# Hand-placed banks, earlier evictions and moved sums in a two-layer hybrid diffusion backbone

## What was changed

The first parts get their banks from a list by chunk in place of 0 to 3 each time, and the ring of banks behind them has another order. The evictions of the first chunk come ahead of more of the scaling: `glu` ahead of `total` and `diag`, `root` behind the evictions and two further shifts, both gate-up products ahead of `total`. The wait for the last tile of `act` stands at the last K tile of the first output tile, by chunk, in place of all three chunks ahead of the down-projection. The sums of group B's second and third chunks move from the end of the in-projection into the out-projection, and in the tail `total`, `diag` and scaling of B's first chunk come ahead of the four `back`, and `diag` and scaling of A's third chunk directly behind them.

```diff
--- before.py
+++ after.py
@@ -443,12 +443,12 @@
 
             pend = {"stats": [], "tag": None}
 
-            def first_part(l, which, four, keys, empties):
+            def first_part(l, which, four, keys, empties, banks):
 
                 got = [weights(u) for u in four]
                 tag = pend["tag"]
                 for c, (t0, W) in enumerate(CH):
-                    bs = [bank(by(c)) for by in empties]
+                    bs = [take(b, by(c)) for b, by in zip(banks[c], empties)]
                     for kt in range(16):
                         if c == 1 and kt == 8 and tag is not None:
                             spread(tag, 2, RB[2], ("hmul2", tag, 2))
@@ -571,8 +571,9 @@
                            [lambda c: ("xa", l, 0, c), lambda c: ("ya", l, 0, c),
                             lambda c: ("v", l, 0, c), lambda c: ("g", l, 0, c)],
                            [lambda c: ("xpad", l, 0, c), lambda c: ("gelu", l, 0, c),
-                            lambda c: ("glu", l, 0, c), lambda c: ("glut", l, 0, c)])
-                ring["of"], ring["n"] = [0, 1, 2, 3, 4, 5, 6], 4
+                            lambda c: ("glu", l, 0, c), lambda c: ("glut", l, 0, c)],
+                           [(0, 1, 2, 3), (0, 1, 4, 3), (0, 5, 2, 3)])
+                ring["of"], ring["n"] = [1, 4, 6, 0, 3, 5, 2], 0
                 pair(1)
                 for n in range(8):
                     if n == 7:
@@ -633,11 +634,6 @@
                                        pvw[:, k, :], start=(k == 0), stop=(k == 3))
                     ins.then_inc(*T.up("mm", "P", l, t, 2))
                 T.also("unit", i)
-                for c in (1, 2):
-                    for t in range(4):
-                        stat_b(l, c, t)
-                for c in (1, 2):
-                    stat_done("B%d" % l, c)
 
             def stat_b(l, c, t):
                 stat("B%d" % l, c, t, lambda tb: sqB[c % 2][:, t, tb * 128:(tb + 1) * 128])
@@ -651,6 +647,12 @@
                 for c, (t0, W) in enumerate(CH):
                     bs = [bank(("xres", l, 6, ft, c)) for ft in range(4)]
                     for i, kt in enumerate(korder):
+                        if (c, i) == (0, 8):
+                            for c2 in (1, 2):
+                                for t in range(4):
+                                    stat_b(l, c2, t)
+                            for c2 in (1, 2):
+                                stat_done("B%d" % l, c2)
                         if (c, i) in roots:
                             g, c2, b2 = roots[(c, i)]
                             spread(g + str(l), c2, b2, ("mn", l, g, 7 if g == "A" else 3, c2))
@@ -718,8 +720,9 @@
                            [lambda c: ("gu", l, 0, 0, c), lambda c: ("gu", l, 0, 1, c),
                             lambda c: ("gu", l, 1, 0, c), lambda c: ("gu", l, 1, 1, c)],
                            [lambda c: ("ff", l, 0, c), lambda c: ("act", l, 0, c),
-                            lambda c: ("ff", l, 1, c), lambda c: ("act", l, 1, c)])
-                ring["of"], ring["n"] = [0, 1, 2, 3, 4, 5, 6], 4
+                            lambda c: ("ff", l, 1, c), lambda c: ("act", l, 1, c)],
+                           [(0, 1, 2, 3), (0, 4, 2, 1), (3, 5, 0, 2)])
+                ring["of"], ring["n"] = [4, 1, 6, 3, 0, 5, 2], 0
                 for q in range(6):
                     nk = QS[q]
                     for t in range(Q0[q], Q0[q] + nk):
@@ -733,8 +736,6 @@
                             for m_ in fmods[("gu", t)]:
                                 mod_tile(*m_)
                     last = Q0[q] + nk - 1
-                    for c in range(3):
-                        e.wait_ge(*T.to("act", l, last, c))
                     nr = 8 if q < 5 else 5 if l == 0 else 2
                     for r in range(nr):
                         unit, i = weights(("dn", l, q, r))
@@ -745,6 +746,8 @@
                                 b = bank(("xres", l, q, ft, c))
                                 bk[("out", l, q, ft, c)] = b
                                 for kt in range(nk):
+                                    if r == 0 and f == 0 and kt == nk - 1:
+                                        e.wait_ge(*T.to("act", l, last, c))
                                     ins = e.matmul(ps[:, b, 0:W], bv[:, kt, f * 128:(f + 1) * 128],
                                                    actb[:, kt, t0:t0 + W], start=(kt == 0), stop=(kt == nk - 1))
                                 ins.then_inc(*T.up("mm", "out", l, q, ft, c))
@@ -931,10 +934,11 @@
                 if l == 0:
                     shift(l, 0, 0, range(16))
                 shift(l, 0, 1, range(4))
+                first_evict(l, 0)
+                shift(l, 0, 1, range(4, 6))
                 if l == 1:
                     root("n1", 2, D)
-                first_evict(l, 0)
-                shift(l, 0, 1, range(4, 16))
+                shift(l, 0, 1, range(6, 16))
                 shift(l, 0, 2, range(4))
                 first_evict(l, 1)
                 shift(l, 0, 2, range(4, 16))
@@ -1057,7 +1061,6 @@
                         x_squares(tag, l, 6, [ft], c)
                 window(tag, l, 6, [13, 14, 15], l, 1)
                 shift(l, 1, 1, range(4))
-                root(tag, 2, D)
                 order = [(t, c) for c in range(3) for t in range(2)]
                 order += [(t, c) for t in range(2, NHT) for c in range(3)]
                 for i, (t, c) in enumerate(order):
@@ -1067,7 +1070,9 @@
                     e.wait_ge(*T.to("gu", l, t, 0, c))
                     act(th[:, i % 4, 0:W], ps[:, bk[("gu", l, t, 0, c)], 0:W], AF.Silu, "ff", "ff", l, t, c)
                     if i == 1:
-                        shift(l, 1, 1, range(4, 16))
+                        shift(l, 1, 1, range(4, 6))
+                        root("f%d" % l, 2, D)
+                        shift(l, 1, 1, range(6, 16))
                         shift(l, 1, 2, range(4))
                     if i == 3:
                         shift(l, 1, 2, range(4, 16))
@@ -1327,12 +1332,13 @@
                 if l == 0:
                     scale_x(l, 0, 0, range(16))
                 scale_x(l, 0, 1, range(4))
+                glu(l, 0, 0)
                 if l == 1:
                     total("n1", 2, 2)
-                glu(l, 0, 0)
+                scale_x(l, 0, 1, range(4, 8))
                 if l == 1:
                     diag("n1", 2)
-                scale_x(l, 0, 1, range(4, 16))
+                scale_x(l, 0, 1, range(8, 16))
                 scale_x(l, 0, 2, range(4))
                 glu(l, 0, 1)
                 scale_x(l, 0, 2, range(4, 16))
@@ -1393,15 +1399,15 @@
                 for c in range(2):
                     diag("A%d" % l, c)
                     scale_m(l, "A", c, range(8))
-                for ft in range(4):
-                    back(l, ft)
                 total("B%d" % l, 0, 0)
                 diag("B%d" % l, 0)
                 scale_m(l, "B", 0, range(4))
+                for ft in range(4):
+                    back(l, ft)
+                diag("A%d" % l, 2)
+                scale_m(l, "A", 2, range(8))
                 total("B%d" % l, 1, 2)
                 total("B%d" % l, 2, 2)
-                diag("A%d" % l, 2)
-                scale_m(l, "A", 2, range(8))
                 diag("B%d" % l, 1)
                 res(l, 0)
                 scale_m(l, "B", 1, range(4))
@@ -1515,7 +1521,6 @@
                     back(l, ft)
                 window(l, 6, "f%d" % l, [13, 14, 15], l, 1)
                 scale_x(l, 1, 1, range(4))
-                total("f%d" % l, 2, 2)
                 order = [(t, c) for c in range(3) for t in range(2)]
                 order += [(t, c) for t in range(2, NHT) for c in range(3)]
 
@@ -1531,9 +1536,11 @@
                        ALU.mult, "act", "act", l, t, c)
 
                 gate_up(0)
+                gate_up(1)
+                total("f%d" % l, 2, 2)
+                scale_x(l, 1, 1, range(4, 8))
                 diag("f%d" % l, 2)
-                gate_up(1)
-                scale_x(l, 1, 1, range(4, 16))
+                scale_x(l, 1, 1, range(8, 16))
                 scale_x(l, 1, 2, range(4))
                 gate_up(2)
                 gate_up(3)
```

## The program it belongs to

```python
def _layer(x, mod, h0, ...):
    shift1, scale1, gate1, shift2, scale2, gate2 = [mod[:, i][:, None, :] for i in range(N_MOD)]
    h = _rmsnorm(x, norm_mix) * (1 + scale1) + shift1
    u = h @ w_in                                            # 2048 -> 3584
    xa, ya, xb, xc = jnp.split(u, [D_A, 2 * D_A, 2 * D_A + D_B], axis=-1)
    xa = _dwconv(xa, conv_a_w, conv_a_b, 2, 1)
    ha, h_last = _rg_lru(xa.astype(jnp.float32), h0, lru_wa, lru_ba, lru_wx, lru_bx, lru_lam)
    out_a = (ha * jax.nn.gelu(ya.astype(jnp.float32))).astype(x.dtype)
    out_b = _fourier(xb).astype(x.dtype)
    out_c = _conformer_conv(xc, conv_c_w, conv_c_b, ln_c_g, ln_c_b)   # v * sigmoid(g), conv, LN, silu
    g_a, g_b, g_c = jnp.split(out_norm, [D_A, D_A + D_B])
    m = jnp.concatenate([_rmsnorm(out_a, g_a), _rmsnorm(out_b, g_b), _rmsnorm(out_c, g_c)], axis=-1)
    x = x + gate1 * (m @ w_out)                             # 2048 -> 2048
    h = _rmsnorm(x, norm_ffn) * (1 + scale2) + shift2
    g_, up = jnp.split(h @ w_gu, 2, axis=-1)                # 2048 -> 2 * 5632
    x = x + gate2 * ((jax.nn.silu(g_) * up) @ w_down)       # 5632 -> 2048
    return x, h_last
```

## Baseline

| | before |
|---|---|
| time, median of 3 runs | 3873.42 us (3810.04 to 4077.62) |
| profiled execution, its time | 3812.29 us |
| profiled execution, span of the slowest core | 3810.7 us (all cores 3794.4 to 3810.7) |
| mean granted TensorE clock, by core | 0.967 to 0.969 |
| PE busy | 3452.6 us (91%) |
| PEld busy | 1904.0 us (50%) |
| DVE busy | 1355.8 us (36%) |
| ACT busy | 907.2 us (24%) |
| POOL busy | 311.8 us (8%) |
| share of the chain that ended last | PE 81%, DVE 6%, ACT 4%, issue 3%, DMA 3% |

### Its profile

The page is one execution under the profiler, slowest core; times in us unless marked ns, Lnnn a source line. Parts: engine busy times, 40 slices in busy tenths (PEclk is TensorE's granted clock), DMA queues, the critical chain, the costliest instruction groups (busy, mean ns, idle before and its releaser), DMA issues.

```text
span 3810.7 us, 56913 instructions; the slowest of 8 cores (3794.4 to 3810.7 us)
## 1 busy us (share of the span) xinstructions
PE 3452.6 (91%) x22244; PEld 1904.0 (50%) x22244; DVE 1355.8 (36%) x1931; ACT 907.2 (24%) x1439; POOL 311.8 (8%) x593
## 2 busy tenths in 40 slices
PE   0489978989999999999998987898999999999997
PEld 0245534545555555555554543454555555555554
DVE  2266565341313131213036756524131222221216
ACT  0556762140000000000025767414000000000002
POOL 2011100001111111111100000000000000000000
PEclk9999978999999999999999998899999999999999
DMA  9778753728666666665672223352433333333333
GB/s 210 128 116 127 112 98 80 161 45 149 109 114 110 117 106 117 107 115 96 120 169 59 59 41 72 77 132 41 78 67 61 67 61 67 62 67 59 62 61 119
DMA packets 119107, 363.93 MB, mean 96 GB/s; under 512 B 16192, under 2 KB 31296, under 8 KB 118848
## 3 DMA queue, kind: packets, MB, share of 16 engines
q0 software_dynamic: 84816, 301.38, 46.9%
q1 hardware_dynamic: 34032, 58.90, 5.0%
HBM read 634.93 MB, written 21.05 MB: 172 GB/s over the span
## 4 chain that ended last, share of the span: by engine, by line
PE 81%; DVE 6%; ACT 4%; issue 3%; DMA 3%; another core or an unknown queue 2%; SPq 1%; DVEq 0%; POOL 0%; ACTq 0%; POOLq 0%
PE ps L440 49%; PE ps L748 18%; PE ps L458 3%; PE ps L699 3%; PE ps L661 2%; DVE sb_x L1084 2%; PE ps L399 2%; DMA sb_hb<-ws 1%; ACT sb_x L791 1%; PE ps L490 1%; ACT sb_x L790 1%; DMA sb_wr<-ws 1%; DVE sb_x L1200 1%; PE ps L433 1%
## 5 line engine op out<-in xcount | busy, mean ns | idle before, releaser
L440 PE MATMUL ps<-sb_hb,sb_wr 128*128 128x512 bf16 (+1 forms) x10368 | 1912.6, 347 | 10.6 <-DMA sb_wr<-ws 6.4
L440 PEld LDWEIGHTS ps<-sb_hb,sb_wr 128*128 128x128 bf16 x10368 | 1016.4, 98 | 890.3 <-issue 53.6
L748 PE MATMUL ps<-sb_m,sb_wr 128*128 128x512 bf16 (+1 forms) x3792 | 688.4, 343 | 6.0 <-DVE sb_m L1095 5.4
L1084 DVE SCALAR_TENSOR_TENSOR sb_x<-ps,sb_modv,sb_x 128x512 f32<-128x512 f32 (+1 forms) x672 | 442.6, 661 | 576.6 <-PE ps L748 351.0
L1095 DVE TENSOR_TENSOR sb_m<-sb_m,ps 128x512 bf16<-128x512 f32 (+2 forms) x276 | 162.9, 593 | 1361.2 <-PE ps L440 1343.4
L790 ACT ACTIVATE sb_m<-ps 128x512 f32<-128x512 f32 (+1 forms) x282 | 146.6, 526 | 2006.3 <-PE ps L440 1986.7
L748 PEld LDWEIGHTS ps<-sb_m,sb_wr 128*128 128x128 bf16 x3792 | 368.7, 98 | 319.9 <-issue 7.8
L1664 POOL DMA_DIRECT2D sb_wr<-ws x532 | 282.0, 535 | 3000.8 <-PE ps L440 1143.7
L797 ACT ACTIVATE sb_hb<-sb_x 128x512 bf16<-128x512 f32 (+1 forms) x240 | 126.0, 553 | 499.9 <-DVE sb_x L1084 336.3
L458 PE MATMUL ps<-sb_hb,sb_wr 128*128 128x512 bf16 (+1 forms) x768 | 159.2, 372 | 41.6 <-DVE sb_m L1224 19.9
L440 PE MATMUL ps<-sb_m,sb_wr 128*128 128x512 bf16 (+1 forms) x864 | 161.4, 347 | 4.5 <-DMA sb_wr<-ws 4.5
(11 more groups left out here) (101 smaller groups left out, 1564.8 us busy)
## 6 DMA issues: line engine op xcount, KB each, us to landing
sb_wr<-ws POOLq DMA_DIRECT2D x532, 512.0 KB, 7.0
sb_x<-xT SPq DMA_DIRECT2D x32, 640.0 KB, 16.0
sb_x<-xs SPq DMA_DIRECT2D x16, 640.0 KB, 5.0
sb_wr<-pstr POOLq DMA_DIRECT2D x18, 512.0 KB, 7.0
xs<-sb_x SPq DMA_DIRECT2D x32, 256.0 KB, 4.5
yT<-sb_x SPq DMA_DIRECT2D x32, 256.0 KB, 2.1
sb_hb<-ws POOLq DMA_DIRECT2D x10, 512.0 KB, 64.9
sb_m<-ws POOLq DMA_DIRECT2D x10, 512.0 KB, 103.5
```

The source lines that it names most:

```text
L440: ins = e.matmul(ps[:, b, 0:W], bv[:, kt, :], src[:, kt, t0:t0 + W], start=(kt == 0), stop=(kt == 15))
L748: ins = e.matmul(ps[:, b, 0:W], bv[:, kt, f * 128:(f + 1) * 128], actb[:, kt, t0:t0 + W], start=(kt == 0), stop=(kt == nk - 1))
L1084: return e.scalar_tensor_tensor(out=out, in0=in0, scalar=scalar, in1=in1, op0=op0, op1=op1).then_inc(*T.up(*key))
```

## A guess before measuring

TensorE, busy 91% of the span, was taken as the bound; 8 us (first parts) + 5 (act wait) + 1 (out-projection), some 14 to 15 us, led from 3812.3 to 3798 us, range 3782 to 3868.

## Measured

About level: a run takes 0.45% less time than it did.

The changed kernel is slightly faster: the ratio of its time to that of before is 0.9955, 95% interval 0.9938 to 0.9972. The profiled execution took 3796.6 us against 3812.3; the six runs of the changed kernel range from 3792.86 to 4238.72 us.

The account below looks back on a forecast made before the run.

Parts of the forecast that it names:

- first parts: Start of both layers' in-projections and FFNs, two chunk borders each: shorter TensorE waits for VectorE's products, 8 us in all.
- act wait: Ahead of the down-projection: TensorE's 5.4 us wait for act's last tile goes away behind earlier K tiles, 5 us.
- out-projection: Matmuls start some 6 us sooner, but layer 0 wins nothing; layer 1 wins about 1 us.
- TensorE is the bound: Whole kernel: TensorE is busy 91% of the span, so only waits in front of its matmuls can be won.
- In-projections: At layer 0's first chunk border TensorE resumes 2.9 us sooner and fewer matmuls are slow, about 4 us per layer.
- The second border: Second chunk border of the in-projection: returns nothing, as scaling follows the same products and paces the 256-token chunk.
- FFN first parts: Start of each FFN: only the second gate-up product leaves the path, about 1 to 1.5 us a layer.
- The moved root: Layer 1's in-projection and both FFNs: root behind an eviction adds 1.28 us table loads, taking back about half that FFN gain.
- Layer 1's out-projection: Out-projection of layer 1: no position adds stand there, so it wins about 1 us.

## Afterwards

### Why the prediction was right, and where it missed

The prediction said 3798 us against 3812.3 for the profiled execution, 0.4% less, and within 2%. The measured ratio is 0.9955, and the profiled execution took 3796.6 us. The main cause of the gain is the free bank in the first parts for the tile whose old bank VectorE's product empties: with the lists of banks alone the four first parts took 181.4 us together, against 192.4 before and 183.2 in the changed kernel. The second cause is the act wait, TensorE's wait for the last gate-up product in front of each down-projection: with it put back, the two FFN stretches took 8.9 us longer than in the changed kernel. The sum came out nearer than its terms, and that is luck: predicted were 8 us for the first parts, 5 for the act wait and 1 for the out-projection; measured were 9.2, 7.1 in the FFN stretches, a loss of 1.5, and 2.5 us in stages that the prediction did not name.

- *TensorE is the bound, so only waits can be won.* Right. It is busy 91% of the span before and after, and what was traced to a place lies in front of a matmul or in the clock behind a wait.
- *In-projections: TensorE resumes 2.9 us sooner at the first border, and fewer of the next matmuls are slow, some 4 us a layer.* Right: the wait in layer 0 fell from 5.40 to 2.70 us, the 64 matmuls behind it from 16.00 to 14.13 us, and the first parts by 4.0 and 3.6 us. These matmuls are slow at the lower clock level behind an idle stretch: 427 ns from one start to the next against 216, at a granted clock of 0.50 over the first 10 of the 64 before, and at 1.00 throughout in the changed kernel. The Trainium skill, "TensorE: Matmul & The Clock Gate" (What's actually happening), has two levels of the clock, 1.2 and 2.4 GHz, and activity releasing the lower one; by that rule, the trace agrees, since the two spacings stand almost 2 to 1.
- *The second border returns nothing.* Right. In layer 0, from the end of the second chunk's matmuls to the start of the first part's last matmul, 12.5 us pass before (199.5 to 212.0 us) and after (195.0 to 207.5), although TensorE starts sooner behind the border: the last chunk goes at the pace of scaling and shift.
- *FFN first parts: only one product leaves the path, 1 to 1.5 us a layer ahead of the cost of the added table loads.* Right in size, 0.7 and 0.9 us with that cost in them. In layer 1 the parts of it moved more: the first wait fell from 6.1 to 3.16 us and the 32 matmuls behind it from 8.59 to 7.07, while 64 matmuls ahead of it went from 14.14 to 15.66 us at the clock and the second wait grew from 1.76 us to 2.8.
- *The moved root costs table loads of 1.28 us.* The mechanism is right, and it should have led to a doubt about moving it: with the root left ahead and the same banks, layer 1's in-projection took 47.0 us in place of 47.7 and the four first parts together 181.4 in place of 183.2. The added loads stand between the evictions of the next border, and the wait there went from 1.43 to 3.52 us. The Trainium skill, "ScalarE: Activation LUTs" (What ACT_TABLE_LOAD costs), gives about 1283 ns for the load and about 1380 ns more for a drain at each switch. The load is 1.28 us in these rows too, but one such load in the changed kernel starts at 2010.60 us, 0.02 us after the eviction in front of it ends (2009.98 + 0.60), and the eviction behind it starts at 2011.89, 0.01 us after the load ends, so no drain is to be seen there, and the measurement decides.
- *The act wait gives 5 us, from the 5.4 us of idle time of its six waits in layer 1's FFN.* The mechanism is right and the size too small. With the wait alone moved, the layer 1 stretch fell by 6.2 us and the layer 0 stretch by 2.1. The idle time left out a part of each wait: from the start of the matmul in front to the start of the one behind, the six waits take 7.0 us before and 0.7 in the changed kernel in layer 1, and 1.3 us more before than in the changed kernel in layer 0, where the prediction saw none. The clock at the end of the FFN does the rest. In layer 0, of the eight cores four had 24 slow matmuls there before and none after, some 0.8 us of the mean. In layer 1 it went the other way: none before, all eight after, 1.7 us each, so the change kept 4.6 of the 6.2 us. The act wait is not the cause of that: slow matmuls appear there with the moved evictions and roots of the first parts.
- *Out-projection: the matmuls start 6 us sooner, then TensorE waits about 5 us for A's third diagonal, and layer 0 wins nothing.* The start and the wait are right, and this is where a gain was lost. The first matmul of the out-projection came 13.2 us behind the Fourier group's last, in place of 19.6; the wait is 5.28 us. What the prediction put at nothing is the clock behind it: on one core the 32 matmuls there took 9.50 us in place of 7.07 at a granted clock of 0.73. From the last matmul of the Fourier group to the end of the first four tiles, layer 0 took 69.1 us in place of 67.2, so it lost 1.9 in the mean. With the same wait of 5.28 us six cores lost about 3 us, and two, on which the clock was back sooner behind the waits, won 1.9 (65.3 us). With the moved sums and the reordered tail alone in the kernel before, the time stayed the same (ratio 1.000). With the diagonal moved in front of the four position adds that stretch took 64.1 us, on every core.
- *Layer 1's out-projection wins 1 us.* Its matmuls start 1.1 us sooner (13.1 us in place of 14.2), but of that 0.4 us is left at the end of the stretch (61.3 to 60.9).

What stays open: 2.5 of the 17.3 us lie in stages whose work the change leaves as it was, nearly all of them in layer 0's out-projection behind its first four tiles (125.2 to 122.7 us), where single cores of one execution differ by up to 7 us. These were not isolated. Nor is it known why the order in the first parts decides at the end of layer 1's FFN whether the matmuls there are slow.

### What to carry to other kernels

When matmuls of a new group wait for evictions, look at which engine frees which bank last: giving the slowest one a spare bank won 11.0 us in four stages, and reordering the evictions around it won nothing more there: it shortened the wait at one border (3.83 to 2.62 us) and lengthened it at the next (1.43 to 3.52), where a function of another table had brought a table load between the evictions. When work is moved out of one wait, follow the engine that it is moved on to the next thing TensorE wants from it: four adds of 1.22 us had only changed the wait that they stood in, and one line more made the difference. A wait costs its own length and the slow matmuls behind it, here 1.5 to 2.4 us on top of 5 to 6 us. Compare from start to start: six idle gaps of 0.9 us were worth 6.3 us, not 5.4.

### What the runs showed of the hardware

The clock fell behind very small gaps, and not every time. At the end of each FFN TensorE does some 30 one-column sums with waits of about 0.33 and 0.28 us between them, and the 24 matmuls that follow took either 5.34 us or 6.93 to 7.03 us (where 23 of them are in the trace, 5.12 or 6.60 to 6.81), at a granted clock of 1.00 or 0.76, with the same instructions and waits directly in front. At the end of layer 0's FFN, with the act wait in its old place (five kernels of forty cores) they were slow 32 times; with it in the new place (three kernels, 24 cores) once. At the end of layer 1's FFN the act wait made no difference: it was 0 of 8 in the kernel before and 0 of 8 with only the wait moved, 8 of 8 in the changed kernel and 7 of 8 with the wait put back there. At that place it went with the order of evictions and roots in the first parts: 31 of 32 cores with the moved order, 2 of 32 without it (8 of 8 with the banks and the order of the first parts alone, 2 of 8 with the banks alone). So here an edit in the first parts, over 1000 us ahead of that stretch, decided its clock, by a path that no run shows.

The clock also comes back after the same wait at different times. In layer 0's out-projection of the changed kernel all cores have waits of 5.3, 2.5 and 2.4 us. On cores 3 and 7 alike its first matmul comes 13.0 us behind the Fourier group's last, and the 16 matmuls at its start took 6.16 us at a granted clock of 0.57 on core 7 and 4.98 us at 0.71 on core 3. Over the stretch such differences sum to 5 us (70.3 and 65.3). The Trainium skill, "TensorE: Matmul & The Clock Gate" (What's actually happening), says that the number of slow matmuls varies from run to run of the same kernel. The traces hold one execution of each kernel, so they show such differences between cores and not between runs. One or two microseconds of a small gain can be such a stretch that appears or goes, and a stage's length should be read beside its granted clock before it is put down to an edit.
